# VectorE adds the four blocks of a head's weights before the denominator's product

## What was changed

VectorE adds the four blocks of a head's weights, each moved to its queries, in place into the columns from 128 on of the fourth block (`E_sum`, whose first 128 columns `num` still reads). Three dependent additions of 384, 256 and 128 columns run per head, right behind the weighting of both heads, ahead of the division of the round before. TensorE takes the denominator as two products in place of four: the first 128 queries from block 0, the other 384 from the sum. A denominator has 512 columns in place of 1,280, twice over for the two passes. The numerator's products stay.

```diff
--- before.py
+++ after.py
@@ -302,6 +302,7 @@
         nmax, rsum, rinv = (floor[:, 0, 16 * n:16 * n + 16] for n in range(3))
 
         E = att[:, 0:4096].rearrange("p (a s n) -> p a s n", a=2, s=4)
+        E_sum = [E[:, p, 3, :] for p in range(2)]
         gb = att[:, 4096:4608]
         gdm = att[:, 4608:5120].rearrange("p (s n) -> p s n", s=4)
         em = att[:, 5120:6144].rearrange("p (a n) -> p a n", a=2)
@@ -455,6 +456,8 @@
         gdm_ready = Count(sem("gdm_ready"), dict(MQ=(4, 2)))
         dec_ready = Count(sem("dec_ready"), dict(MQ=(4, 8)))
         wts_ready = Count(sem("wts_ready"), dict(MQ=(4, 8)))
+        block_step = Count(sem("block_step"), dict(MQ=(4, 4)))
+        blocks_added = Count(sem("blocks_added"), dict(MQ=(4, 2)))
         h_ready = Count(sem("h_ready"), dict(MQ=(4, 2)))
         y7_hi_ready = Count(sem("y7_hi_ready"), one("MQ"))
         y7_lo_ready = Count(sem("y7_lo_ready"), one("MQ"))
@@ -1212,16 +1215,17 @@
 
                 def num_den(i, p):
                     at = 2 * P * i + P * p
-                    for name in (f"num{i}{p}", f"den{i}{p}"):
-                        b = FILL[name]
-                        sum_wait(name)
-                        for s in range(TT):
-                            if b == 6:
-                                pe.wait_ge(wts_ready.sem, wts_ready.at(L, "MQ", i, 4 * p + s + 1))
-                            lhsT = v_sb[:, s, at:at + P] if b == 6 else ones[:, 0:P]
-                            mm = nc.tensor.matmul(bank[b][:, s * P:SEQ], lhsT, E[:, p, s, 0:SEQ - s * P],
-                                                  start=(s == 0), stop=(s == TT - 1))
-                        mm.then_inc(filled[b].sem, 1)
+                    sum_wait(f"num{i}{p}")
+                    for s in range(TT):
+                        pe.wait_ge(wts_ready.sem, wts_ready.at(L, "MQ", i, 4 * p + s + 1))
+                        mm = nc.tensor.matmul(bank[6][:, s * P:SEQ], v_sb[:, s, at:at + P], E[:, p, s, 0:SEQ - s * P],
+                                              start=(s == 0), stop=(s == TT - 1))
+                    mm.then_inc(filled[6].sem, 1)
+                    sum_wait(f"den{i}{p}")
+                    nc.tensor.matmul(bank[7][:, 0:P], ones[:, 0:P], E[:, p, 0, 0:P], start=True, stop=True)
+                    pe.wait_ge(blocks_added.sem, blocks_added.at(L, "MQ", i, p + 1))
+                    nc.tensor.matmul(bank[7][:, P:SEQ], ones[:, 0:P], E_sum[p][:, P:SEQ], start=True, stop=True)\
+                        .then_inc(filled[7].sem, 1)
 
                 def mean(i, p, name, src, ready):
                     b = FILL[name]
@@ -2260,6 +2264,17 @@
                         dve.wait_ge(drained_sem[b], drained[b].at(L, "MQ", i, 2 * p + s // 2 + 1))
                         dve.sem_inc(wts_ready.sem, 1)
 
+                def add_blocks(i, p):
+
+                    V.tensor_tensor(E_sum[p][:, P:SEQ], E[:, p, 0, P:SEQ], E[:, p, 1, 0:SEQ - P], ALU.add)\
+                        .then_inc(block_step.sem, 1)
+                    dve.wait_ge(block_step.sem, block_step.at(L, "MQ", i, 2 * p + 1))
+                    V.tensor_tensor(E_sum[p][:, 2 * P:SEQ], E_sum[p][:, 2 * P:SEQ], E[:, p, 2, 0:SEQ - 2 * P], ALU.add)\
+                        .then_inc(block_step.sem, 1)
+                    dve.wait_ge(block_step.sem, block_step.at(L, "MQ", i, 2 * p + 2))
+                    V.tensor_tensor(E_sum[p][:, 3 * P:SEQ], E_sum[p][:, 3 * P:SEQ], E[:, p, 3, 0:SEQ - 3 * P], ALU.add)\
+                        .then_inc(blocks_added.sem, 1)
+
                 def denominator(c, i, p):
 
                     dve.wait_ge(drained_sem[7], summed(drained, "M", p, i))
@@ -2310,6 +2325,8 @@
                     turn_single(L, "MQ", i, 2)
                     weigh(i + 1, 0)
                     weigh(i + 1, 1)
+                    add_blocks(i + 1, 0)
+                    add_blocks(i + 1, 1)
                     divide(c, i)
                     turn_single(L, "MQ", i, 3)
                     c.close()
@@ -2335,6 +2352,8 @@
 
                 weigh(0, 0)
                 weigh(0, 1)
+                add_blocks(0, 0)
+                add_blocks(0, 1)
                 with dve.Fori(0, 3) as i:
                     heads(Chain(dve, dve_step, L, "MQ", i), i)
                 last_heads(Chain(dve, dve_step, L, "MQ", 3))
```

## What the kernel has to compute

```python
def step(carry, inp):
    ...
    w_ts = jnp.exp(dmat - m_t[..., None]) * jnp.einsum('bhtd,bhsd->bhts', qb, kb)
    ...
    num = dq[..., None] * jnp.einsum('bhtd,bhde->bhte', qb, C) + jnp.einsum('bhts,bhse->bhte', w_ts, vb)
    den = dq * jnp.einsum('bhtd,bhd->bht', qb, n) + jnp.sum(w_ts, axis=-1)
    h = num / jnp.maximum(jnp.abs(den), jnp.exp(-m_t))[..., None]
```

## Where the time went without the edit

| | before |
|---|---|
| time, median of 3 runs | 4507.51 us (4507.15 to 4526.45) |
| the profiled execution's own time | 4497.94 us |
| its span in the profile | 4495.9 us |
| mean granted TensorE clock | 0.99 |
| TensorE products (PE), busy | 4309.2 us, 96% |
| VectorE (DVE), busy | 3118.3 us, 69% |
| GpSimd (POOL), busy | 2698.4 us, 60% |
| ScalarE (ACT), busy | 1810.1 us, 40% |

### Its profile

How to read it: one execution, slowest core, us unless ns; L and a number is a source line. 1 busy time by engine, 2 the same in 40 slices (tenths; PEclk the granted TensorE clock), 3 DMA queues, 4 the chain that set the end, 5 groups by cost and what they waited for, 6 DMA issues and landing times.

```text
span 4495.9 us, 74494 instructions
## 1 busy us (share of the span) xinstructions
PE 4309.2 (96%) x21322; PEld 3674.1 (82%) x21322; DVE 3118.3 (69%) x5279; ACT 1810.1 (40%) x3324; POOL 2698.4 (60%) x1489
## 2 busy tenths in 40 slices
PE   8999999999999999999999999989999999999998
PEld 6777876779999997787777778757899999977777
DVE  6666335548788767888866653355587887678888
ACT  4145023223566653333341550231245666533333
POOL 6843754665577765555568438636655777745554
PEclk9999999999999999999999999999999999999999
DMA  3233944634599998999822339437346999989997
GB/s 107 92 110 99 277 136 130 199 109 132 192 338 347 326 305 295 344 347 333 289 89 89 108 98 297 125 122 220 94 140 203 344 353 321 308 298 344 336 337 269
DMA packets 494907, 1011.80 MB, mean 225 GB/s; under 512 B 51536, under 2 KB 320464, under 8 KB 491856
## 3 DMA queue, kind: packets, MB, share of 16 engines
q1 hardware_dynamic: 420656, 739.77, 51.1%
q0 software_dynamic: 73728, 268.47, 16.6%
q10 hardware_dynamic: 288, 1.05, 0.1%
HBM read 846.57 MB, written 162.53 MB: 224 GB/s over the span
## 4 chain that ended last, share of the span: by engine, by line
PE 73%; DVE 9%; DMA 8%; issue 4%; ACT 2%; POOL 1%; SPq 1%; DVEq 0%; ACTq 0%; POOLq 0%
PE bank L1335 11%; PE pair L992 7%; PE bank L992 6%; DMA ring<-v_tab 6%; PE bank L1392 5%; PE bank L1339 5%; PE bank L1397 5%; PE bank L1387 5%; PE pair L994 3%; PE bank L994 3%; PE pair L1018 3%; PE bank L1366 3%; PE bank L1018 2%; PE bank L1059 2%; PE pair L1059 2%
## 5 line engine op out<-in xcount | busy, mean ns | idle before, releaser
L845 POOL TENSOR_TENSOR w_hi<-ring,ones 128x1024 fp32r<-128x1024 f32 x272 | 537.5, 1976 | 740.1 <-PE bank L1018 249.4
L1335 PE MATMUL bank<-xT,w_hi 128*128 128x384 f32 x2048 | 709.9, 347 | 6.5 <-ACT w_hi L1801 3.4
L848 POOL TENSOR_TENSOR w_lo<-ring,w_hi 128x1024 fp32r<-128x1024 f32 x272 | 691.6, 2543 | 21.3
L1335 PE MATMUL bank<-xl_peer,w_hi 128*128 128x384 f32 x2048 | 689.0, 336 | 0.0
L833 POOL TENSOR_TENSOR w_lo<-ring,w_hi 128x1024 fp32r<-128x1024 f32 x192 | 462.6, 2411 | 298.7 <-ACT w_hi L1801 297.3
L1807 ACT CAST w_hi<-ring 128x1024 fp32r<-128x1024 f32 x252 | 265.5, 1054 | 664.0 <-PE bank L1397 450.7
L2631 DVE TENSOR_TENSOR cl<-att,ch 128x384 fp32r<-128x384 f32 x256 | 352.6, 1377 | 166.3 <-ACT ch L1876 157.6
L839 POOL TENSOR_TENSOR w_lo<-ring,w_hi 128x1024 fp32r<-128x1024 f32 x126 | 301.8, 2395 | 268.7 <-ACT w_hi L1807 268.6
L1392 PE MATMUL bank<-w_hi,cl 128*128 128x512 f32 x1524 | 392.1, 393 | 16.1 <-DVE cl L2631 15.8
L1387 PE MATMUL bank<-w_hi,ch 128*128 128x512 f32 x1524 | 390.5, 392 | 15.4 <-ACT ch L1876 15.2
L1339 PE MATMUL bank<-xT,w_lo 128*128 128x384 f32 x2048 | 396.9, 334 | 0.0
(11 more groups left out here) (388 smaller groups left out, 9436.9 us busy)
## 6 DMA issues: line engine op xcount, KB each, us to landing
ring<-v_tab SPq DMA_DIRECT2D x252, 512.0 KB, 5.6
ring<-w_stream SPq DMA_DIRECT2D x240, 512.0 KB, 3.7
g_spill<-gst SPq DMA_DIRECT2D x240, 192.0 KB, 4.4
vg<-w_spill SPq DMA_DIRECT2D x64, 704.0 KB, 10.4
att<-u_tab SPq DMA_DIRECT2D x320, 128.0 KB, 4.6
u_turned<-att SPq DMA_DIRECT2D x80, 512.0 KB, 5.5
ring<-u_tab SPq DMA_DIRECT2D x256, 128.0 KB, 3.4
ring<-u_turned SPq DMA_DIRECT2D x64, 512.0 KB, 5.9
```

The source lines that it names most:

```text
L845: nc.gpsimd.tensor_tensor(w_hi[b][:, 0:n], src, ones[:, 0:1].to_broadcast([P, n]), ALU.mult)\
L848: nc.gpsimd.tensor_tensor(w_lo[b][:, 0:n], src, w_hi[b][:, 0:n].bitcast(F32), ALU.subtract)\
L1335: nc.tensor.matmul(out, w_hi[s % 2][:, c * P:(c + 1) * P], dense_parts(c)[part], start=(c == 0 and part == 0), stop=False)
```

## Timing with the edit

Run time went up by 0.52%.

The changed kernel takes 4534.30 us (median of 4 runs, 4529.55 to 4535.81) beside 4507.33 us before: 27 us longer, a ratio of 1.0052 with a 95% interval of 1.0033 to 1.0071. The profiled execution took 4535.81 us, with a span of 4534.1 us.

What follows compares the result with a forecast made beforehand. It took the TensorE-VectorE chain of waits as the bound: per layer -2.2 + 2 x (4.3 - 1.1 + 1.6) + (4.3 - 1.1), about +10.6 us; two layers +21, expected +18. Forecast 4525 us, range 4510 to 4540.

Steps and rivals of the forecast that it cites:

- The chain of waits runs through VectorE's leg in rounds 1 to 3, and the adds lie wholly on it there, in idle time in round 0.: Heads' phase: from pair 1 VectorE's work up to the centring is the path; adds lengthen it, but pair 0 hides them.
- The adds take 4.3 us for a pair of heads.: VectorE, ahead of the divisions: six adds a pair take 3.8 us, taken as 4.3 for slowing beside GpSimd.
- The gap of 0.3 us before each of four dependent adds: VectorE's adds: a gap of 0.3 us before each dependent add, counted within 1.9 us per head.
- 1.1 us saved per denominator, on the path five times in a layer.: TensorE's denominators: 1.1 us saved per head; both count in pair 0 (2.2 us), only the second in pairs 1 to 3.
- The clock costs 1.6 us in rounds 1 and 2.: TensorE idles longer before the next products and its clock drops, adding 1.6 us in each of pairs 1 and 2.
- +21 us in sum, 3 of them taken up later.: Whole kernel: about +10.6 us a layer, +21 for two, some taken up in later stages, leaving +18 us, 0.4%.
- no change by the bound of 0.5%: Kernel time: +0.4% counts as no change; chances 0.60 within 0.5%, 0.36 slower, 0.04 faster.

## Review

### Why the time came out so

The main cause: in three of four rounds VectorE ends a wait of TensorE, and the adds stand on the way there. VectorE's leg, from the first weighting of a round's heads to the centring for which TensorE waits, holds the weighting, the division of the round before and now, between them, the adds; it grew from 19.7 to 24.5, 24.5 and 24.0 us. In two layers that is 27.7 us in the traces, where the kernel lost 27 (4507.33 to 4534.30 us). The two figures are close partly by chance, since the rest of the heads' phase grew as well, by 5.7 us in the trace. With the adds alone, and the denominator as before, the kernel took 39 us more: 27.5 on that leg and 12.0 in the rest of the phase, where TensorE's clock fell behind its longer wait; the 16 passes behind the six waits took 41.1 us in place of 30.7. So the adds cost all of the loss. That their place does it, and not VectorE's added work wherever it stands, is read from the traces. One run speaks for it: with six unused products in TensorE's wait and all the adds where they were, the ratio to the kernel before fell from 1.0052 to 1.0018. The run meant to test the place, with the second head's adds moved off the leg, left it open: 4528.16 us, ratio 1.0051 (1.0039 to 1.0063).

The second cause is that lower clock, and it took back what the shorter denominator should have paid. At full clock the ten denominators on the path, five in a layer, would save 12.8 us in all, but the rest of the phase grew. With the short denominator alone, without any adds, the kernel took 4507.56 us beside 4506.35: no gain. Beside the adds it did pay, 11.2 us by the medians (4545.53 to 4534.30). That it pays there because the clock behind the wait is low with either denominator is argued and not shown by a run.

The prediction, step by step:

- *The chain of waits runs through VectorE's leg in rounds 1 to 3, and the adds lie wholly on it there, in idle time in round 0.* Right: in round 0 the adds ended at 636.9 us, ahead of the numerators at 638.8, and in the others the division began 4.2, 4.2 and 2.5 us later behind the last weighting.
- *The adds take 4.3 us for a pair of heads.* Near in size: the leg grew by 4.8, 4.8 and 4.3 us. That is luck in part, because the parts were wrong both ways. The gap of 0.3 us before each of four dependent adds was not there: they followed within 0.04 us. The contention with GpSimd was larger: an add of 0.55 us took 2.25, and in round 3, where the adds met no GpSimd work, a later multiply took 2.59 us instead of 0.69.
- *1.1 us saved per denominator, on the path five times in a layer.* Where the clock was full the saving was 1.28 us (4.31 to 3.03 us for one head), 12.8 us in all on that count. It arrived in round 0. In rounds 1 to 3 it depended on the clock behind the wait: against the adds alone it was nothing in the first layer (round 1: 16 passes 6.21 us, 12 passes 6.22) and 1.6 us or more in the second (round 2: 7.58 and 5.95 us). Why the layers differ is open.
- *The clock costs 1.6 us in rounds 1 and 2.* Right as a mechanism; its size is the step that was furthest off, 6.4 us of the sum for two layers. With six unused products in TensorE's wait, VectorE's leg as long as in the change and the clock at 1.00 behind it, the kernel took 4515.78 us beside 4510.15 for the kernel before, and 20.4 us of the phase went, 15.8 of them in the passes right behind the wait. In round 1 these took 6.22 us where they took 3.03 at full clock: 3.2 us, twice the forecast. The forecast also took one wait for affected. In round 1 the clock fell behind the next wait too, of 2.5 us for the variance of the first head: the products behind it took 1.71 and 3.80 us, before 1.13 and 2.76.
- *+21 us in sum, 3 of them taken up later.* The phase grew by 33.4 us in its trace and the kernel by 27 us in the runs. Of the 12 us that the phase missed the sum by, 2 lie in VectorE's leg (forecast 25.8, measured 27.7) and 10 in the rest, which was to shrink by 4.6 us and grew by 5.7. Whether later stages took up the difference of phase and runs stays open, since the profiled executions differ from the medians by as much. The forecast of no change by the bound of 0.5% sits on the edge: the ratio is 1.0052, interval 1.0033 to 1.0071.

The clock is read here from the granted clock alone. Before, round 1's numerator waited 1.4 us and ran at 1.00; with the change, it waited 6.2 us and the next 6.2 us ran at 0.52; with six unused products in that wait, the same 12 passes ran at 1.00 in 3.29 us. The Trainium skill, page "TensorE: Matmul & The Clock Gate", section "What's actually happening", says that "the default state is throttled, and activity releases the throttle"; the trace agrees, with the 12 passes at 6.22 us behind the wait, and 3.03 us where twelve unused products had run right up to them.

### What to carry to other kernels

Work moved from one engine to another is priced on the path, not by which engine is busier: TensorE at 96% here was waiting for VectorE at 69% just where the adds were put. Before passes are taken off TensorE, look at whether another engine ends the wait behind them; if it does, the passes saved ahead of the wait turn into a longer wait, and the lower clock behind that wait can cost what they saved, as with the short denominator alone here. When an operation is moved off a chain that meets another engine at the memory, look also at what then stands beside that engine: with the second head's adds moved behind the centring, a multiply of 0.69 us took 2.57 beside GpSimd.

### What the runs showed that was not expected

- Fewer passes at the same place took longer: with the short denominator alone and VectorE's leg unchanged at 19.7 us, 12 passes took 4.98 us in round 1, and the 16 of before 4.58. TensorE had waited 2.8 us ahead of them, before 1.4.
- A wait of the same length had two outcomes. The wait of 2.5 us for the variance left the clock at 1.00 in round 1 before, while in round 1 of the change the products behind it ran at a lower one. TensorE by stretch, with the change:

```profile
714.90:717.40 2.50, 0.42 (x3) 1.00 0.53 159
717.40:719.10 1.70, 1.70 (x3) 0.61 0.21 80
719.10:722.90 3.80, 3.80 (x13) 0.72 0.86 259
```

Behind a wait of 6.2 us the same 12 passes took 6.22 us in round 1 of the change, and 5.09 with the second head's adds moved behind the centring. What decides between them was not settled.

- A float32 pass of 512 columns took 0.43 us at a granted clock of 1.00 (24 passes in 10.3 us), and six products, not 12, filled a wait of 6 us.
